# Writing the two layers out, opening the first phase in an order of its own, and shortening the end of the last layer

## What was changed

- The loop over the layers is written out, so that `l` is a number; the loops over pairs inside a phase stay.
- The opening of the first layer (`opens_all`) gets an order of its own: the activations come as tiles 0 to 3 by one queue and 4 to 7 by the other, behind two weight chunks; the token tiles are taken in that order; the splits of weights of pair 1 stand between the token sums; the squares are ScalarE's (before, GpSimd's and VectorE's), in two groups of four, added by GpSimd behind the weight sums of pairs 1 and 2. The matmul that sums them comes one step later, inside the cycle of pair 1.
- In the opening of the second layer's first block the sum of squares is taken right behind the whole pair, as in the other blocks' openings (before, it was taken behind pair 1), and so are root and reciprocal.
- In the first opening the whole pair uses bank 4 in place of bank 7, so the third product of pair 1 no longer waits for the copies of the whole pair.
- S4 is split before S2, in all openings; the squares after attention stand behind the token sums.
- The last phase of the last layer makes no weights and no token sums for a next layer, and ScalarE multiplies the gain into `x` there; a one-column root stands ahead of the last tile's work; the last multiply by `rstd` is shared out anew (two tiles to GpSimd, before three).
- The gains of both layers are loaded once.

```diff
+def opens_all(l, p):
+    return l == 0 and p == 0
+
+
+def is_last(l, p):
+    return l == DEPTH - 1 and p == 2 * PHASES - 1
...
-def made_after(p, u):
-
+def made_after(p, u, last=False):
+
...
-            order += [("up", p, 1, role) for role in ("A11", "S1", "A12", "S2", "S4")]
+            order += [("up", p, 1, role) for role in ("A11", "S1", "A12", "S4", "S2")]
...
+        gains = sb("gains", [P, DEPTH, GAINS])
...
+        FIRST_BANKS = (X_OF[0], Y_OF[0], Z_OF[0], 2 * SUM_PAIR)
...
         y_set = [sem(f"y_set{m}") for m in range(KD)]
-        LATE_Y = (5, 6, 7)
...
             sp.dma_start(raw[0][:, :], w_stream[0]).then_inc(raw_loaded[0], 16)
-            for j in range(1, KD, 2):
-                sp.dma_start(x[:, ORDER[j], :], x_in[:, ORDER[j], :]).then_inc(x_loaded[ORDER[j]], 16)
-                if j == 3:
-                    sp.dma_start(raw[1][:, :], w_stream[1]).then_inc(raw_loaded[1], 16)
+            sp.dma_start(raw[1][:, :], w_stream[1]).then_inc(raw_loaded[1], 16)
+            for m in range(KD // 2, KD):
+                sp.dma_start(x[:, m, :], x_in[:, m, :]).then_inc(x_loaded[m], 16)
             for c in range(2, RAW):
                 sp.dma_start(raw[c][:, :], w_stream[c]).then_inc(raw_loaded[c], 16)
-            later_chunks = w_stream[RAW:STREAM].rearrange("(l c) p w -> l c p w", c=CHUNKS)
-            with sp.Fori(0, DEPTH) as l:
-                for c in range(CHUNKS):
+            for l in range(DEPTH):
+                for c in range(CHUNKS if l < DEPTH - 1 else CHUNKS - RAW):
                     sp.wait_ge(lo_split, nth(lo_split, l, LAST_OF[c] + 1))
-                    sp.dma_start(raw[c % RAW][:, :], later_chunks[l, c]).then_inc(raw_loaded[c % RAW], 16)
+                    sp.dma_start(raw[c % RAW][:, :], w_stream[l * CHUNKS + c + RAW]).then_inc(raw_loaded[c % RAW], 16)
...
+            def first_square(j):
+
+                places = (sqacc[:, :], sq[:, :], early[:, 0, :], early[:, 1, :], gate[:, :], sq[:, :], early[:, 0, :], early[:, 1, :])
+                if j >= 5:
+                    act.wait_ge(sq_sum, j - 3)
+                nc.scalar.activation(places[j], x[:, j, :], ACT.Square).then_inc(sq_sum if j == 0 else sq_one, 1)
+
+            def open_all(l, p):
+
+                count_whole()
+                bulk_hi(l, 0, 0, t1_made, t1_hi_set)
+                make_hi(l, ("up", p, 1, "A11"))
+                make_hi(l, ("up", p, 1, "S1"))
+                for j in range(4):
+                    first_square(j)
+                bulk_hi(l, 0, 1, t2_made, t2_hi_set)
+                make_hi(l, ("up", p, 1, "A12"))
+                copy_s1(l, p, 1, 0, True)
+                make_hi(l, ("up", p, 1, "S4"))
+                make_hi(l, ("up", p, 1, "S2"))
+                copy_p5(l, p, 1, 0, True)
+                bulk_hi(l, 0, slice(2, 4), t4_made, t34_hi_set)
+                park(l, p, FIRST_BANKS)
+                make_hi(l, ("up", p, 1, "S3"))
+                make_hi(l, ("up", p, 2, "A11"))
+                for j in range(4, KD):
+                    first_square(j)
+                make_hi(l, ("up", p, 1, "A22"))
+                make_hi(l, ("up", p, 2, "A12"))
+                make_hi(l, ("up", p, 2, "S1"))
+                copy_u2(l, p, 1, 0)
+                make_hi(l, ("up", p, 2, "S2"))
+                copy_s1(l, p, 2, 0)
+                make_hi(l, ("up", p, 2, "S4"))
+                make_hi(l, ("up", p, 2, "S3"))
+                root(l, N_UP1)
+                copy_p5(l, p, 2, 0)
+                make_hi(l, ("up", p, 3, "A11"))
+                make_hi(l, ("up", p, 2, "A22"))
+                silu(l, p, 1, 0)
+                hidden_hi(l, p, 1, 0, tile_of(p, 1))
+                make_hi(l, ("up", p, 3, "A12"))
+                make_hi(l, ("up", p, 3, "S1"))
+                copy_u2(l, p, 2, 0)
+                make_hi(l, ("up", p, 3, "S2"))
+                up_cycle(l, p, 2)
...
+            def count_whole():
                 for s in (s1_copied, p5_copied, u2_copied, gate_silu, h_hi_set):
                     act.sem_inc(s, 1)
...
-                for role in ("S1", "A12", "S2", "S4"):
+                for role in ("S1", "A12", "S4", "S2"):
                     make_hi(l, ("up", p, 1, role))
-                park(l, p)
-                if p == PHASES:
-                    root(l, N_UP2)
+                park(l, p, WHOLE_BANKS)
+                count_whole()
+                if not opens_all(l, p):
+                    root(l, N_UP2 if p else N_UP1)
...
-                if p == 0:
-                    root(l, N_UP1)
...
-                    for unit in made_after(p, u):
+                    for unit in made_after(p, u, is_last(l, p)):
...
-                        gained_hi(ORDER[j], gains[:, g:g + 1])
+                        if is_last(l, p):
+                            square(l, N_UP2, j)
+                            m = ORDER[j]
+                            nc.scalar.activation(x[:, m, :], x[:, m, :], ACT.Copy, scale=gains[:, l, g:g + 1]).then_inc(y_gained, 1)
+                            if j == KD - 2:
+                                nc.scalar.activation(spare[:, :], epsb[:, :], ACT.Sqrt)
+                            continue
...
-                    if opens(p):
+                    if opens_all(l, p):
+                        open_all(l, p)
+                    elif opens(p):
...
-                    with act.Fori(0, LOOP_TIMES) as i:
-                        for n in range(LOOP_FIRST, LOOP_FIRST + 2):
+                    with act.Fori(0, LOOP_TIMES - opens_all(l, p)) as i:
+                        for n in range(LOOP_FIRST + 2 * opens_all(l, p), LOOP_FIRST + 2 * opens_all(l, p) + 2):
                             up_cycle(l, p, n, i, bass.ds(i * 2 + tile_of(p, n), 1))
...
             act.dma_start(gain0[:, :], first_gain).then_inc(gain_loaded, 16)
-            for j in range(0, KD, 2):
-                act.dma_start(x[:, ORDER[j], :], x_in[:, ORDER[j], :]).then_inc(x_loaded[ORDER[j]], 16)
+            for m in range(KD // 2):
...
             act.wait_ge(gain_loaded, 16)
-            for m in ORDER:
...
                 gained_hi(m, gain0[:, m:m + 1])
-                if m == KD // 2 + 1:
...
                 nc.scalar.activation(b_first[:, m, :], x[:, m, :], ACT.Copy, scale=gain0[:, m:m + 1]).then_inc(b_set, 1)
-            bulk_hi(0, 0, 0, t1_made, t1_hi_set)
-            bulk_hi(0, 0, 1, t2_made, t2_hi_set)
...
                             make_hi(l, unit)
...
                         group_hi(l, j // 4, t2_made, 1, t2_hi_set)
                         group_hi(l, j // 4, t4_made, slice(2, 4), t34_hi_set)
+                    square(l, N_WIN, j)
                     if j == 1:
                         make_hi(l, ("out", OUT_CHUNKS - 1))
                     elif j == 3:
...
                     for role in SUMS:
                         weight_sum(l, p, 1, role)
+                    if opens_all(l, p):
+                        first_sums(range(1, 4))
                     for role in SUMS:
                         weight_sum(l, p, 2, role)
+                    if opens_all(l, p):
+                        first_sums(range(4, KD))
                     with pool.Fori(0, LOOP_TIMES) as i:
                         for n in range(LOOP_FIRST, LOOP_FIRST + 2):
                             for role in SUMS:
...
+            def first_sums(tiles):
+
+                places = (None, sq[:, :], early[:, 0, :], early[:, 1, :], gate[:, :], sq[:, :], early[:, 0, :], early[:, 1, :])
+                for j in tiles:
+                    pool.wait_ge(sq_one, j)
+                    pool.wait_ge(sq_sum, j)
+                    nc.gpsimd.tensor_tensor(sqacc[:, :], sqacc[:, :], places[j], ALU.add).then_inc(sq_sum, 1)
+
             def norm(l, k):
...
-            for m in range(EARLY):
-                pool.wait_ge(x_loaded[m], 16)
-                square_and_add(x[:, m, :], sqacc[:, :], (sq_one, m), (sq_sum, m), m == 0)
-            pool.wait_ge(late_sq, 2 * (KD - EARLY) - 1)
-            pool.wait_ge(sq_sum, EARLY)
-            nc.gpsimd.tensor_tensor(sqacc[:, :], sqacc[:, :], early[:, 0, :], ALU.add).then_inc(sq_sum, 1)
-            with pool.Fori(0, DEPTH) as l:
+            for l in range(DEPTH):
                 ffn(l, 0)
                 pool.wait_ge(norm_summed, nth(norm_summed, l, N_WIN + 1))
...
-            for i, m in enumerate(LATE_Y):
-                pool.wait_ge(y_gained, i + 1)
+            for m in LATE_Y:
+                pool.wait_ge(y_gained, ORDER.index(m) + 1)
                 nc.gpsimd.tensor_tensor(x[:, m, :], x[:, m, :], rstd[:, :], ALU.mult).then_inc(y_set[m], 1)
...
-            def bulk_sums(l, which, columns, lo1=None, lo2=None):
-
-                count = t_count(which, KD // 2 - 1)
+            def open_all(l, p):
+
+                count = t_count(0, KD // 2 - 1)
                 every = slice(0, KD // 2)
                 dve.wait_ge(b_set, nth(b_set, l, count))
-                    make_lo(l, lo1[0])
```

(112 more changed lines are left out.)

52 lines of the change are left out of this document (20 added, 32 removed).

## The computation

```python
def rmsnorm(x, g):
    xf = x.astype(F32)
    y = xf * lax.rsqrt(jnp.mean(xf * xf, axis=-1, keepdims=True) + EPS)
    return (y * g.astype(F32)).astype(x.dtype)

def half_ffn(x, g, w_gu, w_down):
    gate, up = jnp.split(rmsnorm(x, g) @ w_gu, 2, axis=-1)
    return x + FFN_RESIDUAL * ((jax.nn.silu(gate) * up) @ w_down)
...
    for l in range(DEPTH):
        ...
        xp = half_ffn(xp, ffn1_norm[l], ffn1_w_gu[l], ffn1_w_down[l])
        xs = half_ffn(xs, ffn1_norm[l], ffn1_w_gu[l], ffn1_w_down[l])
        xp, sp = token_mix(xp, pos_p, None, *mix_w)
        xs, ss = token_mix(xs, pos_s, (cache_a_k[l], cache_a_v[l], ...), *mix_w)
        xp = half_ffn(xp, ffn2_norm[l], ffn2_w_gu[l], ffn2_w_down[l])
        xs = half_ffn(xs, ffn2_norm[l], ffn2_w_gu[l], ffn2_w_down[l])
    y_prompt = rmsnorm(xp, final_norm)
    y_sample = rmsnorm(xs, final_norm)
```

## The kernel as it stood

| | |
|---|---|
| median of three runs | 2172.54 us |
| profiled execution: its own time / span | 2172.9 us / 2171.1 us |
| PE (matmul) busy | 2050.0 us (94%) |
| DVE (VectorE) busy | 1515.3 us (70%) |
| ACT (ScalarE) busy | 1013.9 us (47%) |
| POOL (GpSimd) busy | 576.9 us (27%) |
| mean granted TensorE clock | 0.98 |
| mean DMA rate | 96 GB/s |

### Its profile

One profiled execution on the slowest core, in us unless ns is written; L12 is line 12 of the kernel. 1 busy time (PEld: TensorE's weight loads), 2 busy tenths in 40 slices (PEclk: granted clock), 3 DMA queues, 4 the chain that ended last, 5 costly groups with the idle time before them and its releaser, 6 DMA issues. The chain is left out here.

```text
span 2171.1 us, 46217 instructions
## 1 busy us (share of the span) xinstructions
PE 2050.0 (94%) x15802; PEld 1949.8 (90%) x15802; DVE 1515.3 (70%) x2603; ACT 1013.9 (47%) x2087; POOL 576.9 (27%) x485
## 2 busy tenths in 40 slices
PE   5899999999998999999989999999999989999995
PEld 5899999997678899999989999999966789999995
DVE  7883896453755986697778659854456588848967
ACT  5662453323644663354456425432255456525543
POOL 4320341211432330232133023212043233203402
PEclk8999999999999999999999999999999999999997
DMA  3233224432001224223322422435300103332342
GB/s 118 94 125 118 88 97 154 173 104 80 11 21 30 78 97 148 85 99 118 116 67 91 155 79 97 136 120 181 109 33 11 31 30 100 133 117 79 101 146 86
DMA packets 59491, 209.24 MB, mean 96 GB/s; under 512 B 6888, under 2 KB 8808, under 8 KB 58792
## 3 DMA queue, kind: packets, MB, share of 16 engines
q1 hardware_dynamic: 52416, 188.90, 26.7%
q10 hardware_dynamic: 6900, 18.10, 2.2%
HBM read 200.15 MB, written 7.41 MB: 96 GB/s over the span
## 5 line engine op out<-in xcount | busy, mean ns | idle before, releaser
L1166 DVE SCALAR_TENSOR_TENSOR w_lo<-raw,w_hi 128x512 fp32r<-128x512 f32 (+2 forms) x309 | 345.0, 1121 | 184.9 <-ACT w_hi L680 184.8
L680 ACT ACTIVATE w_hi<-raw 128x512 fp32r<-128x512 f32 (+2 forms) x309 | 224.2, 732 | 208.9 <-PE banks L1658 171.0
L1684 PE MATMUL banks<-xg_hi,w_hi 128*128 128x272 f32 x1008 | 294.3, 292 | 20.6 <-DVE w_lo L1166 13.4
L1684 PE MATMUL banks<-xg_hi,w_lo 128*128 128x272 f32 x1008 | 292.7, 290 | 0.0
L1684 PE MATMUL banks<-xg_lo,w_hi 128*128 128x272 f32 x1008 | 292.4, 290 | 0.0
L1086 POOL TENSOR_TENSOR w_sum<-raw 128x512 f32<-128x512 f32 x84 | 113.3, 1349 | 636.4 <-PE banks L1684 334.8
L1684 PE MATMUL banks<-t_hi,v_hi 128*128 128x272 f32 x672 | 200.5, 298 | 21.6 <-DVE up L1355 16.9
L1684 PEld LDWEIGHTS banks<-xg_hi,w_hi 128*128 128x128 f32 x1008 | 191.8, 190 | 23.0 <-DVE w_lo L1166 14.9
L1684 PE MATMUL banks<-t_hi,w_hi 128*128 128x272 f32 x672 | 195.8, 291 | 4.3 <-DVE w_lo L1166 4.3
L1684 PE MATMUL banks<-t_hi,w_lo 128*128 128x272 f32 x672 | 195.6, 291 | 0.0
L1684 PE MATMUL banks<-t_lo,w_hi 128*128 128x272 f32 x672 | 194.4, 289 | 0.0
(11 more groups left out here) (219 smaller groups left out, 5455.3 us busy)
## 6 DMA issues: line engine op xcount, KB each, us to landing
raw<-w_stream SPq DMA_DIRECT2D x356, 512.0 KB, 3.8
mla_quv<-w_mla ACTq DMA_DIRECT2D x2, 2048.0 KB, 10.3
bias<-bias_in ACTq DMA_DIRECT2D x2, 1698.5 KB, 6.8
x<-x_in SPq DMA_DIRECT2D x4, 272.0 KB, 7.0
x<-x_in ACTq DMA_DIRECT2D x4, 272.0 KB, 6.9
av_out<-vt ACTq DMA_DIRECT2D x2, 544.0 KB, 2.7
ak_out<-ak ACTq DMA_DIRECT2D x2, 544.0 KB, 4.0
ckv_out<-ckv ACTq DMA_DIRECT2D x2, 544.0 KB, 3.2
```

Source lines behind the costliest of these rows:

```text
L680: nc.scalar.activation(hi, from_, ACT.Copy).then_inc(hi_split, 1)
L1166: nc.vector.scalar_tensor_tensor(lo, from_, 1.0, hi.bitcast(f32), ALU.mult, ALU.subtract).then_inc(lo_split, 1)
L1684: done = mm(banks[:, bank, 0:HALF], w[:, wk], v[k], start=fresh and k == 0 and step == 0, stop=k == KD // 2 - 1 and step == 2, skip_group_ ...
```

## Forecast, written ahead of the run

The prediction took PE to bound the kernel, with gains only where it runs below its steady pace. 13 + 5 + 6 + 2 = 26 us off 2172.5 gave 2147 us, 8 times in 10 between 2132 and 2160.

## Timing with the edit

The edit saved 1.3% of the run time.

The changed kernel takes 2143.94 us (median of four runs, 2140.60 to 2146.24) against 2172.07 us: a ratio of 0.9871, 95% interval 0.9847 to 0.9894, or 28.1 us less. The profiled execution took 2146.24 us, with a span of 2144.4 us.

A forecast was written before the change was run, and what follows sets the result against it.

The forecast's parts named there:

- the four places: First opening 13 us, second layer's opening 5 us, end 6 us, attention 2 us: where the forecast gain was to come.
- Waits against numbers may give 2 us, in attention: In attention, waits against numbers in place of registers were to give perhaps 2 us.
- The 7.72 that the prediction called steady: In steady pairs, PE's claimed pace of 7.72 matmuls per us (579 in 75 us), used to size losses at the openings.
- The straight code would be fetched late: Both layers' code: late instruction fetch, idle issue time at each stage; at 1% 2185 us; chance of slower 0.03.
- The 2185 us of that way out: Whole kernel: the time if idle issue time from late-fetched straight code reached 1% and ate the gain.
- The start gives 13 us, with the splits between the token sums, the squares off VectorE and the first tiles sooner: First 75 us: 13 of 37 us lost come back; the 7.80 us wait goes, about 6 us more from sooner tiles and clock.
- The wait behind the reciprocal may grow: First opening: the norm's sum moves closer to its first use, so this wait stays and may grow by 1 to 2 us.
- Layer 2's opening gives 5 us: Second layer's opening: the 3.51 us wait behind the late norm goes, with part of the slow clock after it: 5 us.
- The end gives 6 us, 4 of them from the token sums: End of last layer: 4 us without token sums; with the 1.28 us table load and the copy gone, 6 us together.

## Looking back

### Why the prediction was right, and which of its terms were not

The change made the kernel 28.1 us faster (ratio 0.9871, 0.9847 to 0.9894), and 25.5 us had been forecast, 2147 us. The direction was right, and so were three of the four places, but that the total came so close is in part luck: the first opening gave 9 us where 13 were forecast, and the written-out layers 9 where 2 were. There is no single cause. The largest single part is the writing out, and the measured gain is made of:

- **Layers written out, about 9 us.** With nothing else changed, the kernel took 2162.5 us against 2171.7 us (ratio 0.9942, 0.9921 to 0.9964).
- **The first opening, about 9 us.** Matmul 1000 of PE's order comes 9.5 us sooner, of which writing out alone brings 0.4.
- **The end of the last layer, 7.5 us.** From PE's last product to the end of the span it is 20.5 us, 28.0 us before.
- **The early norm in layer 2's opening, 1.8 us.** With the norm put back late, that stretch takes 77.7 us instead of 75.9.

These make 27.7 us. The first is shown by whole times, the other three by single traces, in which the same code can differ by 1.5 to 2 us (by 3 us in attention); the whole time of a kernel can't show pieces so small.

**"Waits against numbers may give 2 us, in attention": this term failed, 9.3 us came.** The prediction looked for gains only in the openings and at the end, and put the rest at 2 us. Between the openings and the end the written-out kernel lost 8.3 us in its trace, in pieces of 0.2 to 2.6 us in every stage, 5.7 us of it idle time of PE; the changed kernel lost 6.8 us there. It was not the pace of the steady pairs that rose: PE starts 1579 matmuls in 200 us of them before and 1580 after, 7.9 per us. (The 7.72 that the prediction called steady was of a stretch with waits in it, which makes its losses at the openings too small by less than 1 us.) The waits between the pairs and in attention got shorter, those for ScalarE's attention probabilities most, by 3.6 us in the two layers. There the profile of the kernel before could have told that there was something to get: besides the first two and the last, three more of its slices (from 814, 1086 and 1737 us) have PE busy under 0.9, and it waited 9.8 us in each attention. With the loop, a wait's value is worked out in registers first: the sequencers of VectorE, ScalarE, GpSimd and SyncE ran 5770 register instructions, written out 2448, and PE's own 1545 and 616. That this register work is what delayed the engines is inferred from the counts, and no run added register work alone. At the turn from layer 1 to layer 2, PE stood 1.70 us for nothing that the profile shows and then 1.08 us for VectorE; written out, it waits there 0.66 and 2.34 us, both for VectorE, so the waits at the turn itself gave nothing.

**"The straight code would be fetched late": it was not.** Instruction packets on one queue fell from 77 to 46, and the kernel with only the layers written out was faster. The Trainium skill, "Runtime: NRT & Kernel Launch", section "Instruction fetch mechanics", says that prefetch is sequential and that a taken branch to a far target breaks it, so that straight code is preferred; the packet counts go the same way, and no run here shows a fetch that an engine waited for. The 2185 us of that way out also didn't follow from its 1%: 1% of 2172 us is 22 us, and taken from the gain of 26 us it leaves about 2168 us.

**"The start gives 13 us, with the splits between the token sums, the squares off VectorE and the first tiles sooner": the mechanism was right, the size 9.5.** Pair 1 began 10.8 us sooner (27.79 against 38.59 us). Most of it came with the new orders: with the first four squares and their sums given back to GpSimd and all orders kept, the whole pair ended at 31.7 us, later than before (30.8), and pair 1 still began at 31.55 us, 7.0 us sooner, without the wait of 7.80 us. Matmul 1000 came 6.7 us sooner. Which of the orders does it (the places of the splits, S4 before S2, bank 4, the squares off VectorE) no run tells apart. The other 3.8 us at pair 1, and 2.8 us at matmul 1000, came because GpSimd stood still while VectorE made the remainders of the activations: these took 0.72 to 0.79 us with GpSimd idle, and 1.4 to 1.7 us with GpSimd at work. So the whole pair ended at 23.3 us. Its first matmuls then follow each other without gaps, and PE's matmuls reach their faster pace (0.126 us apart instead of 0.227, at a granted clock of 2.4 instead of 1.2 GHz) at 14.2 us instead of 23.1.

What I had left out is that GpSimd's work was moved and not removed. Its additions now fall at 23 to 29 and 41 to 48 us, beside the remainders that pairs 1 and 2 wait for. These took 1.8 us instead of 0.7, and a new wait of 5.76 us stood ahead of pair 2. With the seven additions left out, PE's idle time from pair 1 to matmul 1000 fell from 15.6 to 10.3 us (13.8 in another trace with the additions), and matmul 1000 came 7.1 us sooner still. The Trainium skill, "SBUF — State Buffer", section "Who interferes with whom", says that a VectorE operation with two SBUF inputs contends with a GpSimd operation that reads SBUF, that one with at most one SBUF input doesn't unless it runs in a two-port mode, and that the order of issue decides which of the two is blocked. The rows agree: the slowed operations have two SBUF inputs (0.68 to 1.82 us), in another trace of the same opening it was one of GpSimd's additions that took 4.09 us while the remainders beside it kept 0.68 us, and an operation whose large input is a PSUM bank takes 0.43 us beside GpSimd's additions and 0.44 us without them.

**"The wait behind the reciprocal may grow": it shrank,** from 3.51 to 1.50 us in the first opening.

**"Layer 2's opening gives 5 us": the wait went, but 2.9 us came,** 1.0 of it with writing out and 1.8 by the early norm (up to 3.3 us in traces where the clock stays up in that stretch). The 3.51 us did go, but 2.52 us now stand for a weight remainder earlier in the opening. That new wait is what the term had left out.

**"The end gives 6 us, 4 of them from the token sums": right as far as it went, and 7.5 us came.** With the weights for a next layer still made, but the token sums, the copy and the late table load gone, the last tile of `x` is written 2.0 us behind PE's last product instead of 6.0, the 4 us of the forecast, and the last stretch falls from 28.0 to 21.6 us. What the prediction left out is that the weights for a next layer hold up the same chain: with them gone and the old end kept, the last stretch takes 23.6 us, 4.4 us less. The two gains, 6.4 and 4.4 us, overlap, and both together give 7.5. VectorE takes its work in order. The last split of weights waits for ScalarE, which waits until PE has used the old weights, so the tile before the last is read only 1.0 us ahead of the end of PE's last product (2142.15 against 2143.1 us) where the changed kernel reads it 8.2 us ahead. Only then do its token sums push the last tile behind them. Take either away and the other mostly fits beside PE's last product. The table load of 1.28 us did leave the path: it now ends at 2119.8 us, under PE's last products.

What stays open: what makes the waits of the written-out kernel shorter, and how much of the 8.3 us in its trace is the clock. In the first attention the clock is 1.7 of the 2.6 us.

### What to carry to other kernels

A loop whose counter enters the values of waits isn't free even where the busiest engine looks busy throughout: write it out alone once and measure. When work is moved from one engine to another, ask which engine it will run beside at its new place; an addition on GpSimd can cost VectorE almost as much as it takes itself. And when two delays share an in-order queue, undo each alone before crediting either: here taking out one gave 6.4 us, the other 4.4 us, and both 7.5 us. Read a piece of 1 to 2 us off more than one trace of the same code before believing it.

### What the runs showed of the hardware that I had not expected

- VectorE's 128x512 remainder with two SBUF inputs takes 0.68 us alone and up to 1.84 us beside GpSimd, and GpSimd's own sum of 1.30 us takes up to 2.13 us; an operation on PSUM banks beside it keeps its 0.43 us.
- Writing out a loop that ran twice took 9.3 us off a kernel whose PE was 94% busy, and the fetched instruction packets of one queue fell with it (77 to 46).
- A stretch of the same code took 170.7, 172.1 and 173.7 us with 3.4, 6.8 and 10.2 us of it at the lower clock: 1.4 to 1.7 us for each 3.4 us.
